# Gates and queries of the own tokens, projected with channels on the partitions

## The chip, the cores and the metric

The kernel runs on the 8 NeuronCores of one Trainium2 chip (cores 0 to 3 are one die, 4 to 7 the other). All cores run the same program on different data. The time is the device time of the slowest core in microseconds (us). A core has a matrix engine (TensorE: PE in the profile, with its weight loads as PEld), VectorE (DVE), ScalarE (ACT), GpSimd (POOL) and SyncE (SP), which here only issues transfers. Engines run on their own and meet at semaphores.

## The reference, cut to what matters

One layer of a decoder trunk. A normalised input `hn` (1024 tokens by 1024 channels) is multiplied by one wide matrix, whose columns are split among four token mixers and their gates:

```
u = hn @ w_in[l]
(ar, ak, av, aw, aa, ag, bq, bf, bi, bg, cq, ck, cv, cg, dx, dg, mg) = jnp.split(u, split_at, -1)
ya = _rwkv7(...) * jax.nn.silu(ag)
yb = _hgrn2(bq, bf, bi, ...) * jax.nn.silu(bg)
yc = _retention(cq, ck, cv, ...) * jax.nn.silu(cg)
yd = _rglru(dx, ...) * jax.nn.silu(dg)
merged = sum(sigmoid(mg)[:, :, b] * (branch_b @ w_branch[l, b]) for b in range(4))
h = h + gate * (merged @ w_out[l])
```

`ag`, `bg`, `cg`, `dg` and `bq` are 256 columns wide, `cq` is 128 wide: together 1408 columns, or 11 blocks of 128. Everything is in float32.

## The kernel before

Each core produces the output of its own 128 tokens and recomputes the history of the mixers over the 1024 tokens before and including them. So what only the own tokens need (the four gates, the two queries, the receptance `ar`, the merge gates `mg`) is projected for 128 tokens alone, from `hn_own` (channels on the partitions, 8 steps `k` of 128 channels, one extra column for the token before).

The matrix engine's order is one program written out. Its second half goes through eight chunks `i` of the RWKV mixer. A chunk is a chain of small products that alternates with VectorE: `rwkv_products` (turns at L1041, products at L1070), then `rwkv_inverse` with five levels (L1092, DVE L2136, L1106, DVE L2145 and L2146, and again). While VectorE works, the matrix engine is given pieces of other work by `fill(count, part)`; each piece ends at a `yield` of the generator `background()`. Before L1092 of each chunk three pieces are filled in, then one after each product of the chain.

The pieces are, in order: in chunk 1 the 16 pieces of `own_gates` (L785: 512 columns of weights; L787: 384 columns), in chunk 2 eight pieces for the columns of `cg` and `dg` (L796) and four of the receptance (L805), at the end of chunk 2 and in the chunks after it the 64 pieces of the merge gates (L851, two to a step). Their weights come from HBM as "slabs", one DMA each from SyncE's queue. From the eleventh slab on they share a ring of four places: the load of a slab waits until the slab four before it was used (semaphore `s_slab_used`).

Which operand stands still matters here. A product is `mm(out, stationary, moving)`. L785, L787, L796 and L851 hold `hn_own[:, k, 1:]` (128 channels by 128 tokens) still and stream the weights through, so the result has tokens on the partitions. L805 holds a 128 by 128 block of the weights still and streams 129 columns of `hn_own`, so the result has channels on the partitions:

```
last = mm(bank[3][:, j * (P + 1):(j + 1) * (P + 1)],
          w[:, 256 * (k % 4) + j * P:256 * (k % 4) + (j + 1) * P], hn_own[:, k, :], ...
```

The mixers want gates and queries with channels on the partitions. So the kernel before copies banks 0, 1 and 2 to the tile `own_tokens` (ACT, in `late(1)` and `early(2)`), the matrix engine turns its 11 blocks at L770 (`turn_own(0)`: 7 blocks, `turn_own(1)`: 4 blocks) into banks 2 and 3, and ACT copies the turned blocks to `own_channels`, with Silu for the gates (`turned_own` in `early(3)`). The turns are no pieces of their own: they stand in `background()` ahead of `merge_gates(1, 2)` and `merge_gates(2, 3)`, in the first three pieces of chunk 3, each behind waits of the matrix engine. `turn_own(1)` uses bank 2 again and so waits until ACT has copied the first half out.

A float32 product of the program appears in the trace as two weight loads and two matmuls (a turn as one of each), so 8 products of a line are 16 rows there.

Of the kernel before, what the change touches and what calls it, by code (L numbers as in the profile page):

```python
# [80 lines left out]
def build(nc, ins, out_d):  # L81
    x_d, w_mod_d, w_in_d, w_branch_d, w_out_d = (ins[n] for n in ("x", "w_mod", "w_in", "w_branch", "w_out"))
    with ExitStack() as ctx:
# [3 lines left out]
        def sem(name):  # L87
            return ctx.enter_context(nc.semaphore(name))
# [43 lines left out]
        s_own_turned = sem("own_turned")  # L132
# [3 lines left out]
        s_own_tm_ready = sem("own_tm_ready")  # L136
# [225 lines left out]
        own_tm = over("own_tokens", 2, 2)  # L362
# [98 lines left out]
        def _(sp):  # L461
# [57 lines left out]
            sp.wait_ge(s_own_ch_ready, 6)  # L519
# [49 lines left out]
        def _(pe):  # L569
# [208 lines left out]

            def own_gates():
# [3 lines left out]
                for k in range(KT):  # L783
                    w = use_slab(k)
                    mm(bank[0][:, :], hn_own[:, k, 1:], w[:, 0:512], start=(k == 0), stop=(k == KT - 1))  # L785
                    yield
                    mm(bank[1][:, 0:384], hn_own[:, k, 1:], w[:, 512:896], start=(k == 0), stop=(k == KT - 1))\  # L787
                        .then_inc(s_slab_used, 1)
                    yield

            def own_gates_and_receptance():

                pe.wait_ge(s_evac, 2 * len(BULK))
                for k in range(KT):
                    w = use_slab(CG_SLAB + k // 2)
                    last = mm(bank[2][:, :], hn_own[:, k, 1:], w[:, 512 * (k % 2):512 * (k % 2) + 512], start=(k == 0),  # L796
                              stop=(k == KT - 1))
# [14 lines left out]

            def turn_own(half):

                for n, blocks in enumerate((range(0, 4), range(4, 7)) if half == 0 else (range(7, NOWN),)):
                    turn_to(2 + n, lambda i: own_tm[:, i * P:(i + 1) * P], blocks, s_own_turned)
# [23 lines left out]
            def merge_gate(b, k):  # L840

                m = MERGE_ORDER.index(b)
                if k == 0 and m == 0:

                    pe.wait_ge(s_own_tm_ready, 2)
# [105 lines left out]
            def background():  # L951
# [17 lines left out]
                pe.wait_ge(s_own_tm_ready, 3)  # L969
                pe.wait_ge(s_own_ch_ready, 1)  # L970
                turn_own(0)
                yield from merge_gates(1, 2)
                pe.wait_ge(s_own_ch_ready, 5)
                turn_own(1)
                yield from merge_gates(2, 3)
# [5 lines left out]
                pe.wait_ge(s_own_ch_ready, 6)  # L981
# [279 lines left out]
        def _(act):  # L1261
# [154 lines left out]
            def turned_own(half):  # L1416

                act.wait_ge(s_own_turned, 2 * half + 1)
                if half == 0:
                    copy(own(AG, 2), tiles(bank[2][:, 0:256]), s_own_ch_ready, ACT.Silu)  # L1420
                    copy(own(BQ, 2), tiles(bank[2][:, 256:512]), s_own_ch_ready)
                    act.wait_ge(s_own_turned, 2)
# [909 lines left out]
```

## Time and profile before

| What | Value |
|---|---|
| median of three runs | 453.75 us (452.01 to 506.23) |
| the profiled execution, its time | 456.32 us |
| span of its slowest core (core 7) | 454.4 us |
| spans of the other cores | 448.3 to 452.5 us |
| PE busy | 430.6 us, 95% of the span |
| DVE busy | 302.6 us, 67% |
| ACT busy | 162.8 us, 36% |

All rows below are those of core 7, in us from the start of its span. The profile's busy time of PE counts the ends of pipelined matmuls as modelled, so a piece's cost is read from the start of its first matmul to the start of the next thing on PE.

### The profile page before, as it was taken

How to read it: one execution, taken by the hardware profiler on the slowest of the kernel's cores; microseconds unless marked ns; L12 is line 12 of the kernel's file. 1: busy time of each engine (PE TensorE's matmuls, PEld its weight loads, DVE VectorE, ACT ScalarE, POOL GpSimd, SP SyncE). 2: the span in 40 equal slices, each digit the busy share in tenths (PEclk: the TensorE clock that was granted, in tenths of full speed). 3: DMA queues.
4: the chain of work that ended last, by engine and by line, in shares of the span. 5: the costliest groups of instructions: out<-in, count | busy, mean ns of one | idle time of the engine just before them, and what ended most of it. 6: DMA issues, size and time to landing. Idle time of an engine off the chain costs nothing.

```text
span 454.4 us, 11958 instructions; the slowest of 8 cores (448.3 to 454.4 us)
## 1 busy us (share of the span) xinstructions
PE 430.6 (95%) x5230; PEld 304.9 (67%) x5230; DVE 302.6 (67%) x606; ACT 162.8 (36%) x286; POOL 55.6 (12%) x46
## 2 busy tenths in 40 slices
PE   5899999999999999989999999999999999999894
PEld 5898787888777579988955565555754554555453
DVE  0698973699996999937267464657367364588733
ACT  4733555411543619180221515053070270402111
POOL 0000021068423133513000000000000000000000
PEclk9899989999999999999999999999999999999897
DMA  7989961011113201061067877776155469558321
GB/s 211 294 258 261 290 175 46 0 26 45 51 43 102 61 23 46 25 155 58 4 161 180 231 197 217 173 203 206 52 158 163 115 180 270 161 170 206 94 71 46
DMA packets 35700, 61.66 MB, mean 136 GB/s; under 512 B 3520, under 2 KB 24256, under 8 KB 35648
## 3 DMA queue, kind: packets, MB, share of 16 engines
q1 hardware_dynamic: 34064, 55.59, 44.6%
q10 hardware_dynamic: 1584, 5.31, 3.9%
q8 instruction: 41, 0.67, 0.6%
q14 instruction: 11, 0.09, 0.1%
HBM read 60.36 MB, written 0.52 MB: 134 GB/s over the span
## 4 chain that ended last, share of the span: by engine, by line
PE 77%; DVE 10%; ACT 8%; DMA 3%; issue 1%; ACTq 0%; SPq 0%; DVEq 0%
PE bank L583 15%; PE bank L851 12%; PE bank L605 9%; PE bank L1258 3%; PE bank L866 3%; PE bank L1106 3%; PE bank L1092 2%; PE bank L659 2%; PE bank L668 2%; PE bank L663 2%; DVE slots L1616 2%; DMA merged<-in_w_mod 2%; PE bank L751 2%; DMA slots<-in_x 2%; PE bank L785 1%
## 5 line engine op out<-in xcount | busy, mean ns | idle before, releaser
L851 PE MATMUL bank<-slots,hn_own 128*128 128x512 f32 x128 | 68.9, 632 | 1.3 <-ACT merge_sig L1409 1.3
L583 PE MATMUL bank<-hn_hi,w_hi 128*128 128x512 f32 x96 | 39.0, 406 | 0.0
L583 PE MATMUL bank<-hn_hi,w_lo 128*128 128x512 f32 x96 | 38.0, 396 | 0.0
L605 PE MATMUL bank<-w_hi,hn_hi 128*128 128x256 f32 x128 | 38.0, 297 | 0.0
L583 PE MATMUL bank<-hn_lo,w_hi 128*128 128x512 f32 x96 | 38.0, 396 | 0.0
L1553 ACT ACTIVATE slots<-stage,tab 128x128 f32<-128x128 f32 x16 | 5.6, 394 | 86.7 <-DVE stage L2146 86.7
L605 PE MATMUL bank<-w_lo,hn_hi 128*128 128x256 f32 x128 | 36.4, 284 | 0.0
L605 PE MATMUL bank<-w_hi,hn_lo 128*128 128x256 f32 x128 | 36.3, 284 | 0.0
L558 POOL CAST w_hi<-w_raw 128x512 fp32r<-128x512 f32 x20 | 16.7, 836 | 156.9 <-PE bank L583 65.6
L560 POOL TENSOR_TENSOR w_lo<-w_raw,w_hi 128x512 fp32r<-128x512 f32 x20 | 34.9, 1743 | 1.6
L1359 ACT ACTIVATE slots<-bank 128x512 f32<-128x512 f32 x20 | 11.5, 597 | 55.2 <-PE bank L583 41.3
L1409 ACT ACTIVATE slots<-bank 128x256 f32<-128x256 f32 (+2 forms) x38 | 12.1, 343 | 43.8 <-PE bank L1127 17.6
L1092 PEld LDWEIGHTS bank<-stage 32*32 32x32 f32 x1024 | 11.0, 107 | 22.7 <-DVE stage L2146 12.2
L851 PEld LDWEIGHTS bank<-slots,hn_own 128*128 128x128 f32 x128 | 20.0, 188 | 9.2 <-issue 5.0
L605 PEld LDWEIGHTS bank<-w_hi,hn_hi 128*128 128x128 f32 x128 | 24.8, 194 | 0.8 <-issue 0.2
L1106 PEld LDWEIGHTS bank<-stage 32*32 32x32 f32 x1024 | 10.9, 107 | 21.3 <-DVE stage L2136 16.8
L605 PEld LDWEIGHTS bank<-w_lo,hn_hi 128*128 128x128 f32 x128 | 24.8, 194 | 0.2 <-issue 0.2
L605 PEld LDWEIGHTS bank<-w_hi,hn_lo 128*128 128x128 f32 x128 | 24.8, 194 | 0.0
L2145 DVE TENSOR_TENSOR stage<-stage,bank 128x128 f32<-128x128 f32 x32 | 9.2, 287 | 22.6 <-PE bank L1106 22.0
L2136 DVE TENSOR_TENSOR stage<-bank,tab 128x128 f32<-128x128 f32 x32 | 9.3, 291 | 21.5 <-PE bank L1092 21.0
L2117 DVE TENSOR_TENSOR stage<-bank,tab 128x128 f32<-128x128 f32 x16 | 4.7, 292 | 26.5 <-PE bank L1070 26.2
L583 PEld LDWEIGHTS bank<-hn_hi,w_hi 128*128 128x128 f32 x96 | 18.0, 188 | 6.2 <-issue 2.0
(327 smaller groups left out, 934.4 us busy)
## 6 DMA issues: line engine op xcount, KB each, us to landing
slots<-in_w_in SPq DMA_DIRECT2D x32, 512.0 KB, 4.8
slots<-in_w_mod SPq DMA_DIRECT2D x32, 256.0 KB, 7.0
w_raw<-in_w_in SPq DMA_DIRECT2D x20, 256.0 KB, 3.2
slots<-in_x SPq DMA_DIRECT2D x9, 512.0 KB, 9.2
slots<-in_w_branch SPq DMA_DIRECT2D x8, 512.0 KB, 4.1
slots<-in_w_out SPq DMA_DIRECT2D x5, 512.0 KB, 5.5
w_raw<-in_w_in SPq DMA_DIRECT2D x4, 512.0 KB, 9.3
slots<-in_w_in SPq DMA_DIRECT2D x16, 128.0 KB, 3.3
```

What stands on the lines that cost most here:

```text
L558: nc.gpsimd.tensor_copy(w_hi[p][:, :, :], w_raw[p][:, :, :]).then_inc(s_pool_step, 1)
L560: nc.gpsimd.tensor_tensor(w_lo[p][:, :, :], w_raw[p][:, :, :], w_hi[p][:, :, :].bitcast(F32), ALU.subtract).then_inc(s_w_lo_ready, 1)
L583: last = mm(bank[banks[n]][:, :], w[p][:, k4, :], h[:, k, n * HALF:(n + 1) * HALF], start=(p == 0 and k4 == 0 and q == 0), stop=(p == 1 an ...
L605: last = mm(bank[i // 2][:, cs], h[:, 2 * g + kk, i * P:(i + 1) * P], values(w[p])[:, kk, :], start=(g == 0 and kk == 0 and q == 0 and i % ...
L851: last = mm(bank[n][:, :], hn_own[:, k, 1:], w[:, n * HALF:(n + 1) * HALF], start=(k == 0), stop=(k == KT - 1))
L866: last = mm(bank[banks[n]][:, :], y_all[:, b, k, :], w[:, n * HALF:(n + 1) * HALF], start=(k == 0), stop=(k == 1))
L1092: last = mm(bank[5][r, 32 * h:32 * h + 32], m13(h)[r, c0:c0 + 32], Td[r, h, :], start=True, stop=True, tile_position=(32 * q, 32 * q))
L1106: last = mm(bank[6][r, 32 * h:32 * h + 32], v_lev[r, h, :], Ud[r, h, :], start=True, stop=True, tile_position=(32 * q, 32 * q))
L1258: last = mm(o, merged_ch[:, k, :], w[:, cs], start=(k == 0), stop=(k == KT - 1))
L1359: nc.scalar.activation(slot(PROJ[BULK[bi]])[:, halves(n)], bank[banks[n]][:, :], ACT.Copy)\
L1409: nc.scalar.activation(dst, src, func).then_inc(s, 1)
L2136: nc.vector.tensor_tensor(v_lev, v_new, level, MUL).then_inc(s_a_v_ready, 1)
```

## The change

The 11 blocks are projected the way the receptance already is: a 128 by 128 block of weights is held still and the 128 own tokens are streamed. A product of 512 columns becomes four of 128, one of 384 becomes three. The pieces, the slabs and the banks stay. The results come out with channels on the partitions; ACT copies them straight to `own_channels` where it copied them to `own_tokens`, and in chunk 3 it applies Silu to the three groups of gates in place. The turns, `own_tokens`, the two semaphores and the waits of the matrix engine for them are gone. Waits on `s_own_ch_ready` count anew: four copies (three of banks 0 to 2, one of the receptance), then three Silu.

```diff
-            sp.wait_ge(s_own_ch_ready, 6)
+            sp.wait_ge(s_own_ch_ready, 4)
             sp.dma_start(gate_bias, ...)
...
+            def own_blocks(o, w, k, count):
+
+                for c in range(count):
+                    last = mm(bank[o][:, c * P:(c + 1) * P], w[:, c * P:(c + 1) * P], hn_own[:, k, 1:],
+                              start=(k == 0 and c == 0), stop=(k == KT - 1), skip_group_check=True)
+                return last
             def own_gates():
                 for k in range(KT):
                     w = use_slab(k)
-                    mm(bank[0][:, :], hn_own[:, k, 1:], w[:, 0:512], start=(k == 0), stop=(k == KT - 1))
+                    own_blocks(0, w, k, 4)
                     yield
-                    mm(bank[1][:, 0:384], hn_own[:, k, 1:], w[:, 512:896], start=(k == 0), stop=(k == KT - 1))\
-                        .then_inc(s_slab_used, 1)
+                    own_blocks(1, w[:, 512:896], k, 3).then_inc(s_slab_used, 1)
                     yield
             def own_gates_and_receptance():
...
-                    last = mm(bank[2][:, :], hn_own[:, k, 1:], w[:, 512 * (k % 2):512 * (k % 2) + 512], start=(k == 0),
-                              stop=(k == KT - 1))
+                    last = own_blocks(2, w[:, 512 * (k % 2):512 * (k % 2) + 512], k, 4)
...
             def merge_gate(b, k):
...
-                    pe.wait_ge(s_own_tm_ready, 2)
+                    pe.wait_ge(s_own_ch_ready, 2)
...
             def background():
...
                 yield "late 2"
-                pe.wait_ge(s_own_tm_ready, 3)
-                pe.wait_ge(s_own_ch_ready, 1)
-                turn_own(0)
-                yield from merge_gates(1, 2)
-                pe.wait_ge(s_own_ch_ready, 5)
-                turn_own(1)
-                yield from merge_gates(2, 3)
+                yield from merge_gates(1, 3)
                 yield from merge_gates(3, 6)
...
-            def turned_own(half):
-                act.wait_ge(s_own_turned, 2 * half + 1)
-                if half == 0:
-                    copy(own(AG, 2), tiles(bank[2][:, 0:256]), s_own_ch_ready, ACT.Silu)
-                    copy(own(BQ, 2), tiles(bank[2][:, 256:512]), s_own_ch_ready)
-                    act.wait_ge(s_own_turned, 2)
-                    copy(own(BG, 2), tiles(bank[3][:, 0:256]), s_own_ch_ready, ACT.Silu)
-                    copy(own(CQ), tiles(bank[3][:, 256:384]), s_own_ch_ready)
-                else:
-                    copy(own(CG, 4), tiles(bank[2][:, :]), s_own_ch_ready, ACT.Silu)
+            def own_silu():
+                act.wait_ge(s_own_ch_ready, 4)
+                for ct, n in ((AG, 2), (BG, 2), (CG, 4)):
+                    copy(own(ct, n), own(ct, n), s_own_ch_ready, ACT.Silu)
...
-                    copy(own_tm[:, 896:1408], bank[2][:, :], s_own_tm_ready)
+                    copy(own(CG, 4), tiles(bank[2][:, :]), s_own_ch_ready)
                 if i == 3:
-                    turned_own(0)
-                    turned_own(1)
+                    own_silu()
...
-                    copy(own_tm[:, 0:512], bank[0][:, :], s_own_tm_ready)
-                    copy(own_tm[:, 512:896], bank[1][:, 0:384], s_own_tm_ready)
+                    copy(own(AG, 4), tiles(bank[0][:, :]), s_own_ch_ready)
+                    copy(own(BG, 3), tiles(bank[1][:, 0:384]), s_own_ch_ready)
...
             def receptance():
-                dve.wait_ge(s_own_ch_ready, 6)
+                dve.wait_ge(s_own_ch_ready, 7)
...
             def hgrn_exponents():
-                dve.wait_ge(s_own_ch_ready, 6)
+                dve.wait_ge(s_own_ch_ready, 4)
```

The matrix engine's order at the start of chunk 1, the first place where `own_gates` stands. Before:

```order
L1070 MATMUL bank<-stage 64x64 x16
L785 MATMUL bank<-slots,hn_own 128x512
L787 MATMUL bank<-slots,hn_own 128x384
L785 MATMUL bank<-slots,hn_own 128x512
L1092 MATMUL bank<-stage 32x32 x16
L787 MATMUL bank<-slots,hn_own 128x384
```

And with the change (line numbers are lower by a few: L1061 is the former L1070, L1083 the former L1092, L779 the new `own_blocks`):

```order
L1061 MATMUL bank<-stage 64x64 x16
L779 MATMUL bank<-hn_own,slots 128x128 x11
L1083 MATMUL bank<-stage 32x32 x16
L779 MATMUL bank<-hn_own,slots 128x128 x3
L1097 MATMUL bank<-stage 32x32 x16
```

The same pieces stand at the same places of the chain; each is cut into blocks.

The start of chunk 3 on the matrix engine, with the waits of each row. Before:

```order
L1070 MATMUL bank<-stage 64x64 x16
L770 MATMUL bank<-tab,own_tokens 128x128 [waits own_ch_ready,own_tm_ready]
L770 MATMUL bank<-tab,own_tokens 128x128 x6
L851 MATMUL bank<-slots,hn_own 128x512 [waits slab_landed1]
L851 MATMUL bank<-slots,hn_own 128x512
L770 MATMUL bank<-tab,own_tokens 128x128 [waits own_ch_ready]
L770 MATMUL bank<-tab,own_tokens 128x128 x3
L851 MATMUL bank<-slots,hn_own 128x512 [waits slab_landed2]
L1092 MATMUL bank<-stage 32x32 [waits a_x_ready,a_tm_ready]
```

And with the change (L848 is the former L851):

```order
L1061 MATMUL bank<-stage 64x64 x16
L848 MATMUL bank<-slots,hn_own 128x512 x3
L1083 MATMUL bank<-stage 32x32 x16
```

The eleven turns and their waits are gone from between L1070 and L1092; the three merge pieces are left.

ScalarE's order in `early(3)`. Before, and with the change:

```order
L1409 ACTIVATE own_channels<-bank 128x256 [waits own_turned]
L1409 ACTIVATE own_channels<-bank 128x256
L1409 ACTIVATE own_channels<-bank 128x256 [waits own_turned]
L1409 ACTIVATE own_channels<-bank 128x128
L1409 ACTIVATE own_channels<-bank 128x512 [waits own_turned]
```

```order
L1400 ACTIVATE own_channels<-own_channels 128x256 [waits own_ch_ready]
L1400 ACTIVATE own_channels<-own_channels 128x256
L1400 ACTIVATE own_channels<-own_channels 128x512
```

Five activations that waited for the turns become three that wait only for copies of ACT's own.

## Rows read from the trace of the kernel before

**Rows 1.** The page: busy time of the engines; shares of the chain that ended last.

```profile
PE 430.6 (95%) x5230; PEld 304.9 (67%) x5230; DVE 302.6 (67%) x606; ACT 162.8 (36%) x286; POOL 55.6 (12%) x46
...
PE 77%; DVE 10%; ACT 8%; DMA 3%; issue 1%; ACTq 0%; SPq 0%; DVEq 0%
```

**Rows 2.** Stage 276.3 to 301: busy of PE, PEld, DVE, ACT, POOL; clock, DMA, GB/s.

```profile
276.30:301.00 24.70, 24.08 (x463) 13.25 (x462) 14.02 (x41) 6.48 (x16) 0.00 (x0) 1.00 0.78 208
```

**Rows 3.** Timeline of PE (start, duration, line, count): three pieces ahead of L1092, chunks 1 and 2.

```profile
229.71 1.12 PE L785 MATMUL bank<-slots,hn_own 128*128 128x512 f32 x2
...
232.31 0.45 PE L1092 MATMUL bank<-stage 32*32 32x32 f32 x32
...
253.98 2.84 PE L796 MATMUL bank<-slab,hn_own 128*128 128x512 f32 x6
256.75 0.45 PE L1092 MATMUL bank<-stage 32*32 32x32 f32 x32
```

**Rows 4.** Timeline of PE: single wide pieces inside the chain, 384 and 512 columns.

```profile
243.75 0.91 PE L787 MATMUL bank<-slab,hn_own 128*128 128x384 f32 x2
244.59 0.45 PE L1106 MATMUL bank<-stage 32*32 32x32 f32 x32
...
258.96 1.13 PE L796 MATMUL bank<-slots,hn_own 128*128 128x512 f32 x2
260.01 0.45 PE L1092 MATMUL bank<-stage 32*32 32x32 f32 x32
```

**Rows 5.** Timeline: one receptance piece, weight blocks standing, four products of 129 columns.

```profile
265.94 0.97 PEld L805 LDWEIGHTS bank<-hn_own,slots 128*128 128x128 f32 x8
265.94 1.16 PE L805 MATMUL bank<-hn_own,slots 128*128 128x129 f32 x8
267.03 0.45 PE L1092 MATMUL bank<-stage 32*32 32x32 f32 x32
```

**Rows 6.** Instructions of L805: durations in ns, min/median/max, first and last start.

```profile
L805 PEld LDWEIGHTS bank<-hn_own,slots x32: 186/192/193, 265.9 to 271.8; 128*128 128x128 f32 x32
L805 PE MATMUL bank<-hn_own,slots x32: 272/275/378, 265.9 to 271.9; 128*128 128x129 f32 x32
```

**Rows 7.** Timeline of all engines at the start of chunk 3.

```profile
277.93 0.98 PE L770 MATMUL bank<-tab,own_tokens 128*128 128x128 f32 x7
...
278.75 1.88 PE L851 MATMUL bank<-slots,hn_own 128*128 128x512 f32 x4
...
279.68 0.72 DVE L2126 TENSOR_TENSOR stage<-bank,tab 128x256 f32<-128x256 f32 x2
280.10 1.10 ACT L1409 ACTIVATE own_channels<-bank 128x256 f32<-128x256 f32 x4
...
281.25 0.66 PE L770 MATMUL bank<-tab,own_tokens 128*128 128x128 f32 x4 [0.62 <-ACT own_channels L1409]
...
281.75 1.02 PE L851 MATMUL bank<-slots,hn_own 128*128 128x512 f32 x2
281.94 0.60 ACT L1409 ACTIVATE own_channels<-bank 128x512 f32<-128x512 f32 x1 [0.74 <-PE bank L770]
...
282.70 0.45 PE L1092 MATMUL bank<-stage 32*32 32x32 f32 x32
```

**Rows 8.** Timeline of PE: pieces of own_gates after which the chain made PE wait.

```profile
237.60 0.45 PE L1106 MATMUL bank<-stage 32*32 32x32 f32 x32 [0.28 <-DVE stage L2136]
...
240.89 0.45 PE L1106 MATMUL bank<-stage 32*32 32x32 f32 x32 [0.54 <-DVE stage L2136]
```

**Rows 9.** SyncE's issues, the use of the slab issued at 276.53, landing of all L515 loads.

```profile
276.53 0.33 SPq L515 DMA_DIRECT2D slots<-in_w_in  x1
...
288.53 1.09 SPq L520 DMA_DIRECT2D gate_bias<-in_b_gate  x1
...
288.44 1.13 PE L851 MATMUL bank<-slots,hn_own 128*128 128x512 f32 x2
...
DMA to landing us min/median/max: 2.4/4.4/8.0
```

More of the change, by code:

```diff
@@ L131, in build @@
         s_rot_done = sem("rot_done")
-        s_own_turned = sem("own_turned")
         s_ret_kv_done = sem("ret_kv_done")
@@ L135, in build @@
         s_ret_q_turned = sem("ret_q_turned")
-        s_own_tm_ready = sem("own_tm_ready")
         s_sig_ready = sem("sig_ready")
@@ L361, in build @@
         r_mixed = own_ch[:, NOWN + 3:NOWN + 5, :]
-        own_tm = over("own_tokens", 2, 2)
         sig = [over(f"merge_sig{i}", (2, 3, 17, 18)[i]) for i in range(4)]
@@ L811, in own_gates_and_receptance @@
                         yield
-            def turn_own(half):
-                for n, blocks in enumerate((range(0, 4), range(4, 7)) if half == 0 else (range(7, NOWN),)):
-                    turn_to(2 + n, lambda i: own_tm[:, i * P:(i + 1) * P], blocks, s_own_turned)
             def turn_keys(src, done):
@@ L980, in background @@
                 yield from merge_gates(8, 9)
-                pe.wait_ge(s_own_ch_ready, 6)
+                pe.wait_ge(s_own_ch_ready, 4)
                 turn_keys(PROJ[CK], s_kz_turned)
```

## The prediction

> **What bounds the kernel now.** I read the page first: the matrix engine is busy 95% of the span, and 77% of the chain that ended last lies on it [rows 1]. The reader should see in this that work taken off PE counts and work taken off ACT (36% busy) or DVE does not, unless PE waits for it. But a mean says little about a stage, so I went on to the stages that the change touches, chunks 1 to 3 of the second half (228 to 301 us), and read there with the view by windows what PE has left: in the stage from 276.3 to 301 it is busy 24.08 of 24.70 us, at a granted clock of 1.00, which is 2.4 GHz, and the transfers stand at 0.78 [rows 2]. So PE sets the pace here too, and supply has some room. Third, the timeline of PE. What counts is the distance from the start of a piece to the start of the next thing on PE, since a busy time holds the end of a pipelined matmul as modelled. It shows pieces followed by the chain without a gap [rows 4], and a few after which the chain made PE wait [rows 8]. The place at which PE is held longest by what is to be removed is the start of chunk 3 [rows 7].
>
> **What the narrow blocks cost.** A piece of 512 columns inside the chain takes 260.01 - 258.96 = 1.05 us, one of 384 columns 244.59 - 243.75 = 0.84 us [rows 4]. The new form is in the kernel already: the receptance holds weight blocks still and streams 129 columns. Four such products take 267.03 - 265.94 = 1.09 us [rows 5], one column more each than the new blocks. So a piece of 512 grows by 0.04 us. For three blocks I need the step: the eight matmuls of that piece last 1.16 us; the first is recorded with 378 ns, the longest, and the usual one with 275 [rows 6], so seven steps take 1.16 - 0.378 = 0.78 us, 0.112 us each. One block less is two steps less: 1.09 - 0.22 = 0.87 us, 0.03 more than 0.84. There are 16 pieces of 512 (8 of L785, 8 of L796) and 8 of 384 (L787): 16 x 0.04 + 8 x 0.03 = 0.88 us. Some of it lies beside a wait: after two of the pieces of 384 PE waited 0.28 and 0.54 us for DVE [rows 8], so their 0.03 costs nothing there (if that cover went, 0.06 us). I take +0.8 us.
>
> The bounds: below, nothing, since four times 128 columns are 512 columns. Above, the load of each block is not hidden and paces the stream: 186 to 193 ns for each load [rows 6], 0.19 us for each of 2 x 88 = 176 loads, 33.4 us, against the present stream of 16 x 0.86 + 8 x 0.69 = 19.3 us (three pieces of 512 in a row take 256.75 - 253.98 = 2.77 us, that is two further pieces in 2.77 - 1.05 = 1.72 us, 0.86 each; 512, 384 and 512 take 232.31 - 229.71 = 2.60, which leaves 0.69 for 384 [rows 3]). That would be +14.1 us. I stay at the low end, because rows 5 are this operation, on this operand, in this stage: the loads there last 0.19 us each and yet follow one another so closely that eight end within 0.97 us; they lie beside the matmuls.
>
> A rule speaks against the change here. The Trainium skill, in TensorE: Matmul & The Clock Gate, section on the back-to-back issue gap, says that in a stream of load and matmul pairs a product of 128 columns takes about 81 ns and one of 512 about 131 ns, so that four narrow ones cost 2.5 times the wide one. Worked out from its figures, an estimate: each of the 176 narrow passes would take 0.43 x 81 / 131 = 0.27 us, 46.8 us in all, and the sum below would be 26 us above the present time where mine is 1.2 below. The trace disagrees: a wide pass takes 0.43 us (half of 0.86) and a narrow one 0.112, so four narrow ones cost 1.04 times the wide one [rows 3, 5, 6].
>
> **What the removed turns give back.** At the start of chunk 3, PE has three merge pieces to do between L1070 and L1092. It does seven turns first (277.93 to 278.75), two pieces, waits 0.62 us for ACT, does four turns (281.25 to 281.75) and the third piece; L1092 starts at 282.70, so from the first turn to it are 4.77 us [rows 7]. Three pieces of the same form take 2.77 us in chunk 2, between the same two lines [rows 3]. With the turns gone L1092 comes at 277.93 + 2.77 = 280.70: **-2.00 us**. What is late next is DVE: L1092 needs its L2126, which ends at 279.68 + 0.72 = 280.40 [rows 7] and does not wait for anything removed. So PE is still the later by 0.3, and the saving can grow to at most 2.3. At least, it is the time of the turns themselves, 0.82 + 0.50 = 1.32 us, if some other wait took the place of the 0.62.
>
> **What moves on other engines.** ACT: three copies from the banks keep their place and size; only their target differs. In chunk 3 five activations (1.10 and 0.60 us, the last ending at 282.54 [rows 7]) become three Silu in place, behind nothing but ACT's own copies. ACT's next work belongs to the end of the chain in this chunk, some products after L1092, so this costs and gains nothing; if that cover were gone it would be below 1 us, and a gain. DVE reads the gates first in chunk 4, well after. SyncE: gate_bias was issued at 288.53 [rows 9], six microseconds after the sixth own_channels was ready, since the slab loads ahead of it in the queue wait for merge pieces; the lower count moves nothing. No DMA is added or dropped. Slabs of merge weights are wanted earlier than now: the third by up to 2 us, and so on. The tightest that I found is the fifth, issued at 276.53, used at 288.44, and so at 286.44 with the change; at the longest landing of any slab, 8.0 us, it is there at 284.53, with 1.9 us to spare [rows 9].
>
> **Sum.** -2.0 + 0.8 = -1.2 us. On the profiled execution, 456.32 us (span 454.4), that is 455.1 (span 453.2). This execution is 2.6 us above the median of the runs shown, 453.75; so for the median I say **452.5 us**. Everything after chunk 3 hangs on PE's own progress, the slabs too, so I see nothing that gives the gain back.
>
> **Rivals.** (1) The gain is taken back: PE comes to the merge pieces 2 us earlier and stands there, because a slab or DVE is late, and only the dearer blocks are left. Time: 453.75 + 0.8 = 454.6. For it speaks that the transfers are at 0.78 in this stage [rows 2] and that DVE is only 0.3 us ahead of PE at L1092 [rows 7]; against it the 1.9 us to spare at the fifth slab. Chance 0.20. (2) Slower: the loads of the blocks pace the 24 projection pieces of chunks 1 and 2, so the stream costs 14.1 us more and the time is 453.75 - 2.0 + 14.1 = 465.9. It makes the kernel 2% (9.1 us) slower from a step of (19.3 + 2.0 + 9.1) / 176 = 0.173 us on, against 0.112 measured at the receptance. For it: 88 products are five and a half times the receptance's 16, and these weights come from places of which only some were read as a standing operand before. Against it: rows 5. Chance 0.05. It is the mechanism behind the Trainium skill's rule above, whose figures would make it dearer still.
>
> My forecast gets 0.72, with its own range from -2.3 + 0 to -1.3 + 0.9: 451.4 to 453.4. The last 0.03 is for what I did not think of, 0.01 of it on the fast side beyond 2% and 0.02 within.
>
> **Range and chances.** The forecast's ends and rival 1 give 451.4 to 454.6; the executions shown scatter from 1.7 below to 2.6 above the median, which the new median shares. So 449.8 to 456.5. Faster by over 2% (about what a measurement of this kernel tells from no change; below 444.7): 0.01. Slower by over 2% (above 462.8): 0.05, rival 2. Within: 0.94.
>
> **What would show it.** In the changed profile a piece of four blocks should take 1.09 us and one of three 0.87 from its start to the next group, with loads under 0.12 us apart; if they are 0.17 or more apart, rival 2 holds. In chunk 3 three merge pieces should stand between L1070's and L1092's successors with 2.8 us in all; if L1092's successor waits for DVE or a slab there, the saving is smaller. Nowhere in chunks 3 and 4 should PE wait for a transfer. The span from the start of chunk 1 to chunk 4 should shrink by 1.2 us; if it does and the time does not, the difference is scatter.

## The result, and the profile after

The changed kernel takes 458.41 us (median of 457.15 to 497.41); the ratio to the kernel before is **1.0116, 95% interval 1.0082 to 1.015**. The forecast was 452.5 us and a range of 449.8 to 456.5: a change within 2%, as said, but on the wrong side and outside the range. (In the executions near 500 us, of both kernels, one die ran at a lower granted clock; ratios leave out such executions and any over 1.5% above the fastest of their kernel, medians do not.)

The profiled execution takes 459.19 us. Its page, with the lines that answer to [rows 1] and the queue of instructions (packets, MB, share), and the span and clock of each core:

```profile
PE 429.2 (94%) x5347; PEld 314.2 (69%) x5347; DVE 302.4 (66%) x606; ACT 162.2 (35%) x284; POOL 53.9 (12%) x46
...
q8 instruction: 42, 0.69, 0.6%
...
PE 77%; DVE 8%; ACT 5%; DMA 4%; SPq 3%; issue 2%; ACTq 0%; DVEq 0%
```

```profile
core 0: 455.1 us, clock 0.986
core 1: 447.2 us, clock 0.995
core 2: 457.3 us, clock 0.984
core 3: 448.2 us, clock 0.995
core 4: 451.3 us, clock 0.994
core 5: 446.5 us, clock 0.992
core 6: 448.3 us, clock 0.992
core 7: 448.3 us, clock 0.995
```

The busy time of PE on this page is 1.4 us lower than before, but that is luck: core 2 spent a part of it at half the clock, as will be seen. The middle over the eight cores went from 426.0 to 424.9 us. Five cores are at 446.5 to 448.3 us; in the profiled execution before none was below 448.3. Three are not: 0, 2 and 4. The time is that of the slowest core, so the question is what happened on core 2.

**The pieces came out as forecast.** Timeline of PE, core 2, chunk 1 (L1061, L1083, L1097 are the former L1070, L1092, L1106):

```profile
229.60 0.94 PE L779 MATMUL bank<-hn_own,slots 128*128 128x128 f32 x6
230.47 0.45 PE L1097 MATMUL bank<-stage 32*32 32x32 f32 x32
...
231.23 1.16 PE L779 MATMUL bank<-hn_own,slots 128*128 128x128 f32 x8
232.32 0.45 PE L1083 MATMUL bank<-stage 32*32 32x32 f32 x32
```

Four blocks take 232.32 - 231.23 = 1.09 us, three 230.47 - 229.60 = 0.87. And the three merge pieces at the start of chunk 3, core 2:

```profile
275.38 2.84 PE L848 MATMUL bank<-slots,hn_own 128*128 128x512 f32 x6
...
278.15 0.45 PE L1083 MATMUL bank<-stage 32*32 32x32 f32 x32
```

That is 2.77 us where 4.77 stood [rows 7]. Both terms of the sum are there in the single pieces.

**Then PE stands with nothing to wait for.** Timeline of PE, core 2, some microseconds later (in brackets the idle time before the row and what ended it):

```profile
283.51 0.26 PE L1097 MATMUL bank<-stage 32*32 32x32 f32 x8
285.30 0.39 PE L1097 MATMUL bank<-stage 32*32 32x32 f32 x24 [1.53 <-issue]
285.62 1.12 PE L848 MATMUL bank<-slots,hn_own 128*128 128x512 f32 x2
286.68 0.45 PE L1083 MATMUL bank<-stage 32*32 32x32 f32 x32
287.06 1.12 PE L848 MATMUL bank<-slots,hn_own 128*128 128x512 f32 x2
288.12 0.45 PE L1097 MATMUL bank<-stage 32*32 32x32 f32 x32
288.50 0.45 PE L1141 MATMUL bank<-stage,slots 64*64 64x64 f32 x8
288.88 1.13 PE L848 MATMUL bank<-slots,hn_own 128*128 128x512 f32 x2
289.93 0.43 PE L1083 MATMUL bank<-stage 32*32 32x32 f32 x26
292.69 0.26 PE L1083 MATMUL bank<-stage 32*32 32x32 f32 x6 [2.32 <-issue]
292.88 0.48 PE L1156 MATMUL bank<-slots,stage 64*64 64x64 f32 x4
...
293.98 2.07 PE L848 MATMUL bank<-slots,hn_own 128*128 128x512 f32 x2
295.98 0.65 PE L1097 MATMUL bank<-stage 32*32 32x32 f32 x32
```

Three things are to be seen. The stands fall into the middle of a group of 32 equal products (after 8 of them, then after 26), where no semaphore is waited for; the releaser is "issue", that is none. Between the two stand 24 + 2 + 32 + 2 + 32 + 8 + 2 + 26 = 128 matmuls, each with its weight load: 256 instructions of PE. And after the second the wide pieces take 2.07 us instead of 1.12. The view by windows names that (us; busy and count of PE, PEld, DVE, ACT, POOL; granted clock; DMA share; GB/s):

```profile
293.00:302.50 9.50, 9.50 (x100) 4.67 (x102) 2.22 (x8) 0.69 (x2) 0.00 (x0) 0.50 0.19 57
```

Granted clock 0.50, that is 1.2 GHz, throughout these 9.5 us, behind an engine that had worked for 5.07 us of the 7.39 between the two stands' ends and then stood for 2.32. (On core 4 a stand of 2.60 us, at 291.32, slowed the wide pieces too, but the one at 296.54 took 1.12 us again.)

What PE was waiting for stands in the view of the DMA queues of core 2, first from 285.3 to 290.2, then from 290.2 to 291.3 (packets, MB, share of the 16 engines' time):

```profile
q1 hardware_dynamic: 254, 0.95, 87.6%
```

```profile
q1 hardware_dynamic: 69, 0.25, 81.1%
q8 instruction: 1, 0.02, 5.0%
```

q8 carries instructions, 0.69 MB in 42 packets over the run, so 16 KB each. They are PE's: cut into blocks of 256, PE's instructions have 42 borders here and 41 in the kernel before, on every core as many as q8 has packets. From 285.3, when PE entered the block of 256 that it was to leave at 290.37, no packet of q8 moved for five microseconds, while q1 (slabs, and gate_bias issued at 283.98) held the engines at 87.6%. The packet ran from 290.31 to 291.19, and PE went on at 292.69. The Trainium skill, in Runtime: NRT & Kernel Launch, section on instruction fetch mechanics, says that an engine's instructions are refilled in blocks of 16 KiB, 256 instructions, over a DMA queue of its own while the block before is executed, and that crossing a border is "mostly hidden". The size agrees with the 128 pairs counted above; the hiding does not: this border cost 2.32 us, and the clock behind it more.

Is it always so? The 17 traces of this document, of eight cores each, hold 183 stands of PE over 0.35 us without a releaser after the first 30 us. Counting PE's instructions from the start, all 183 stand at the same place of a block of 256, to within one instruction, and each ended 1.0 to 1.6 us after a packet of q8 had ended.

**The account of core 2.** One distance holds the whole change: from the first L1061 of chunk 1 to the first of chunk 4. Before, on core 7, and after, on core 7:

```profile
229.08 0.69 PE L1070 MATMUL bank<-stage 64*64 64x64 f32 x32
...
302.54 0.69 PE L1070 MATMUL bank<-stage 64*64 64x64 f32 x32
```

```profile
225.36 0.69 PE L1061 MATMUL bank<-stage 64*64 64x64 f32 x32
...
298.21 0.69 PE L1061 MATMUL bank<-stage 64*64 64x64 f32 x32
```

73.46 us became 72.85 there. Over the eight cores it was 73.27 to 73.93 before (middle 73.37) and is 72.85 to 81.13 after; on core 2 it is 306.74 - 225.94 = 80.80. Core 7 passed both borders of core 2 without a stand and at the full clock, and so shows what core 2 lost there:

```profile
283.72 0.45 PE L1097 MATMUL bank<-stage 32*32 32x32 f32 x32
284.11 1.12 PE L848 MATMUL bank<-slots,hn_own 128*128 128x512 f32 x2
...
288.42 0.45 PE L1083 MATMUL bank<-stage 32*32 32x32 f32 x32
288.80 0.34 PE L1156 MATMUL bank<-slots,stage 64*64 64x64 f32 x4
```

From the first group to the wide piece behind it core 7 takes 0.39 us and core 2 285.62 - 283.51 = 2.11; from the second group to L1156 it is 0.38 against 292.88 - 289.93 = 2.95. From there to chunk 4 core 7 takes 298.21 - 288.80 = 9.41 us and core 2, for the most part at half the clock, 306.74 - 292.88 = 13.86. So the two stands cost 1.72 + 2.57 = 4.29 us and the clock 4.45, together 8.74. Without them core 2 would have taken 80.80 - 8.74 = 72.06 us, 1.31 less than the middle of before: the forecast gain lies under the loss.

The same chunk by chunk, where nothing else came between: chunk 1 went from 24.28 to 24.57 us on every core, chunk 2 from 23.76 to 24.02 on the quickest, chunk 3 from 25.23 to 23.24 on core 7. The narrow blocks cost 0.55 us and the turns gave back 1.99. (Core 7 as a whole shows less because it lost 1.0 us in chunk 2, part of it in a stand of 0.35 at 258.10.)

### The profile page after: what moved, and what is told of

It is laid out like the page before. It is cut to its first block, busy times and chain, and to the rows that moved or that the text cites. A ratio compares the mean times of both kernels' runs of the same rounds, so it can differ in the third digit from the quotient of the medians.

```text
span 457.3 us, 12189 instructions; the slowest of 8 cores (446.5 to 457.3 us)
## 1 busy us (share of the span) xinstructions
PE 429.2 (94%) x5347; PEld 314.2 (69%) x5347; DVE 302.4 (66%) x606; ACT 162.2 (35%) x284; POOL 53.9 (12%) x46
## 4 chain that ended last, share of the span: by engine, by line
PE 77%; DVE 8%; ACT 5%; DMA 4%; SPq 3%; issue 2%; ACTq 0%; DVEq 0%
PE bank L580 15%; PE bank L848 13%; PE bank L602 9%; DMA slots<-in_w_mod 4%; PE bank L779 3%; PE bank L1249 3%; PE bank L863 3%; PE bank L1097 3%; PE bank L1083 2%; PE bank L656 2%; PE bank L665 2%; PE bank L660 2%; DVE slots L1600 2%; PE bank L748 2%; SPq L471 1%
## 5 line engine op out<-in xcount | busy, mean ns | idle before, releaser
L848 PE MATMUL bank<-slots,hn_own 128*128 128x512 f32 x128 | 71.8, 657 | 1.2 <-ACT merge_sig L1400 1.2
L557 POOL TENSOR_TENSOR w_lo<-w_raw,w_hi 128x512 fp32r<-128x512 f32 x20 | 32.7, 1635 | 1.6
L848 PEld LDWEIGHTS bank<-slots,hn_own 128*128 128x128 f32 x128 | 20.8, 195 | 9.8 <-issue 5.4
L1097 PEld LDWEIGHTS bank<-stage 32*32 32x32 f32 x1024 | 11.3, 108 | 20.7 <-DVE stage L2120 12.3
L1083 PEld LDWEIGHTS bank<-stage 32*32 32x32 f32 x1024 | 11.1, 107 | 20.7 <-issue 9.3
```

What stands on the lines that cost most here:

```text
L557: nc.gpsimd.tensor_tensor(w_lo[p][:, :, :], w_raw[p][:, :, :], w_hi[p][:, :, :].bitcast(F32), ALU.subtract).then_inc(s_w_lo_ready, 1)
L848: last = mm(bank[n][:, :], hn_own[:, k, 1:], w[:, n * HALF:(n + 1) * HALF], start=(k == 0), stop=(k == KT - 1))
L1083: last = mm(bank[5][r, 32 * h:32 * h + 32], m13(h)[r, c0:c0 + 32], Td[r, h, :], start=True, stop=True, tile_position=(32 * q, 32 * q))
L1097: last = mm(bank[6][r, 32 * h:32 * h + 32], v_lev[r, h, :], Ud[r, h, :], start=True, stop=True, tile_position=(32 * q, 32 * q))
```

## The experiments

Theory **F**: PE fetches its instructions in blocks of 256; a fetch is late where dense loads are under way, and PE stands if the block before it is executed sooner than the next arrives. The change moves the borders (it adds 64 products, 256 instructions, and drops 11 turns, 22 instructions) and brings PE and the loads of chunk 3 closer together. Rivals: **D**, the earlier loads alone do it, wherever the borders lie; **W** and **N**, the narrow blocks themselves. In the table the stretch is that from chunk 1 to chunk 4, over the cores of the profiled execution; the third column has the longest stand without a releaser between 275 and 300 us, and the number of cores with one over 0.35. Medians belong to their own sessions, in which the kernel before had 452.16 (a_pad64 to a_gb), 454.34 (a_again to b_gb), 452.2 (a_pad224, a_gb_pad224_2), 452.3 (the runs with 24) and 453.64 us (the thin ones).

| kernel | median us | stand, cores | stretch, us | ratio to before (95%) |
|---|---|---|---|---|
| before | 453.75 | none | 73.27 to 73.93 | |
| changed | 458.41 | 2.87, 7 | 72.85 to 81.13 | 1.0116 (1.0082 to 1.015) |
| a_pad64 | 453.85 | none | 71.98 to 78.90 | 1.0026 (1.0 to 1.0051) |
| a_pad128 | 453.45 | none | 71.82 to 73.40 | 1.003 (1.0004 to 1.0055) |
| b_pad224 | 452.08 | none | 73.26 to 74.07 | 1.0003 (0.9983 to 1.0023) |
| a_gb | 452.76 | 1.25, 3 | 72.13 to 74.68 | 1.0012 (0.9978 to 1.0047) |
| a_again | 461.31 | 2.32, 5 | 72.35 to 82.78 | 1.0101 (1.0059 to 1.0143) |
| a_wide | 458.16 | 3.15, 6 | 71.98 to 80.56 | 1.0056 (1.0016 to 1.0095) |
| a_gb_pad224 | 452.99 | 0.43, 4 | 71.82 to 73.70 | 0.9971 (0.9947 to 0.9996) |
| b_gb | 454.43 | 0.46, 1 | 73.27 to 74.29 | 1.0016 (0.9997 to 1.0036) |
| a_pad224 | 454.95 | 3.32, 6 | 72.10 to 81.46 | 1.0007 (0.9978 to 1.0036) |
| a_gb_pad224_2 | 451.46 | 1.23, 5 | 71.85 to 73.26 | 0.9978 (0.9955 to 1.0001) |
| a_pad24 | 455.69 | 2.61, 7 | 71.94 to 78.83 | 1.0064 (1.0045 to 1.0082) |
| a_gb_pad24 | 455.00 | 2.82, 6 | 72.25 to 79.84 | 1.0059 (1.0038 to 1.008) |
| a_pad24_thin | 454.31 | 1.12, 5 | 72.50 to 76.69 | 1.001 (0.9985 to 1.0034) |
| a_gb_thin | 454.61 | 0.40, 1 | 71.82 to 77.19 | 1.0027 (1.0 to 1.0055) |
| b_thin | 454.90 | none | 73.27 to 74.40 | 1.0023 (1.0004 to 1.0043) |

### Moving the borders of the changed kernel: a_pad64, a_pad128

```diff
             warm(20)
+            pad(16)        # 32 in a_pad128
...
+            def pad(count):
+                for z in range(count):
+                    q = z % 4
+                    r = slice(32 * q, 32 * q + 32)
+                    mm(bank[6][r, P:P + 32], ident[r, 32 * q:32 * q + 32], ident[r, 0:32], start=True, stop=True, ...)
```

A product is four instructions, so these move every later border by 64 and 128 instructions.

> Theory F (instruction fetch): PE's instructions arrive in blocks of 256 (16 KB, queue q8); the fetch of a block begins when PE enters the block ahead of it, and PE stands when that transfer waits behind bulk loads for longer than PE needs for its block. The change adds 234 rows to PE's program and so moves every block border after the projections; two short blocks (5.4 and 4.8 us) now lie at 278 and 284 us, where loads are dense. This kernel adds 64 rows of tiny products (16 of 32 by 32) in a gap at the start where PE waits for DVE anyway, which moves the borders by 64 rows: the blocks there become 6.7 and 5.3 us long, at 275 and 282. F expects no stand above 1 us of PE in 275 to 300 us on any core, the slowest core at 449 to 452 and the time at 451 to 454, 0.99 to 1.00 of the kernel before. Rival D (the transfers themselves: slabs and the bias row of the gate asked for earlier, whatever the borders) expects stands of 1.5 to 3 us as with the change, time 457 to 459. Rival W (the narrow blocks cost what they cost in chunks 1 and 2) expects 457 to 459 and no stands needed for it.

> As the kernel with 64 rows, with 128 rows of filling (half a block). The blocks near the dense loads are then 6.3 us at 280 and 5.4 us at 287. F expects no stand above 1 us, time 451 to 454; D and W expect 457 to 459.

The stands at 282 to 293 us are gone on all eight cores of both, though work was added and every load was left in its place. D falls as far as it leaves the borders out. The times are in F's range, but both kernels are some 0.003 slower than before, where F had at most 1.00 for a_pad64. What is lost now is lost at other borders: in a_pad64 on core 2 at 270 us, after which a receptance piece takes 274.46 - 272.44 = 2.02 us instead of 1.09 [rows 5],

```profile
270.21 0.25 PE L1105 MATMUL bank<-stage 32*32 32x32 f32 x5 [1.89 <-issue]
...
272.44 2.09 PE L815 MATMUL bank<-hn_own,slots 128*128 128x129 f32 x8
274.46 0.44 PE L1123 MATMUL bank<-stage 32*32 32x32 f32 x16
```

and in a_pad128 on every core for 1 to 2 us at 355 to 360 us, among products so small that a block of 256 is soon done (the kernel before stands there too, on seven cores, for 0.4 to 0.9 us).

### The same borders in the kernel before: b_pad224

The kernel before with `pad(56)`, 224 instructions: from chunk 3 on its borders lie within 10 of the changed kernel's.

> The kernel before, with 224 rows of filling in the same gap and nothing else changed. Its blocks then are 5.4 us at 283 and 4.8 us at 288, as short as those that the change has at 278 and 284. F expects stands of 1 to 3 us there on some cores and a time of 456 to 460, 1.005 to 1.015 of the kernel before. D and W expect the time of the kernel before within 0.2%.

F's number was missed: 452.08 us and no stand. The view of the queues says why. Core 2 enters a block at 284.1; from 284.3 to 285.1, and then from 285.1 to 286.6:

```profile
q1 hardware_dynamic: 3, 0.01, 39.3%
```

```profile
q1 hardware_dynamic: 33, 0.14, 54.3%
q8 instruction: 1, 0.02, 5.8%
```

The border falls into a gap between two loads, and the fetch is through 2.5 us after it. So the place of the borders alone does not do it either.

### No narrow block at all: a_wide, beside the changed kernel again: a_again

```diff
-                    own_blocks(0, w, k, 4)
+                    mm(bank[0][:, :], hn_own[:, k, 1:], w[:, 0:512], start=(k == 0), stop=(k == KT - 1))
...
```

and likewise for the two other pieces.

> The changed kernel itself once more, beside the other runs of this call, as their measure. Theory F (PE's own instructions come late, in blocks of 256, where dense transfers stand in their way): 456 to 460 us, 1.008 to 1.015 of the kernel before; on two to four cores PE stands 1.5 to 3 us at 282 to 293 us with no releaser, 256 instructions of PE apart. Were the slowdown a matter of one session, the ratio would be within 0.997 to 1.003.

> The changed kernel with the 24 pieces projected as before, in products of 512 and 384 columns, and no turns: the gates and queries come out in the wrong layout. It has 22 instructions of PE fewer than the kernel before and 256 fewer than the changed one, so the borders of the blocks of 256 lie at the same instructions of chunk 3 and after as in the changed kernel. Theory F: the stands of the changed kernel come back at about 282 and 290 us on some cores, 1 to 3 us each, and the time is 454 to 459 us although 0.8 us of narrow blocks and all added instructions are gone. Theory N (the narrow blocks themselves, by their 256 added instructions in chunks 1 and 2, do it): no stands, and the prediction's -2.0 us is seen whole: 450 to 451 us, 0.994 to 0.997 of before.

This is the sharpest of the runs. a_wide has less work than either kernel and none of the new products, and yet it is slower than before. It has exactly one block of 256 fewer than the changed kernel, so its borders in chunk 3 cut the same groups at the same product. Core 4:

```profile
284.35 0.39 PE L1092 MATMUL bank<-stage 32*32 32x32 f32 x24 [0.48 <-issue]
...
291.74 0.30 PE L1078 MATMUL bank<-stage 32*32 32x32 f32 x6 [2.32 <-issue]
...
293.07 2.07 PE L843 MATMUL bank<-slots,hn_own 128*128 128x512 f32 x2
```

Again 8 and 24, 26 and 6, the same 2.32 us and the same 2.07. N and W fall: it is not what the narrow products cost. On the three cores without a long stand the stretch is 71.98 to 72.07 us, 1.3 to 1.4 below the middle of before and not 2.0; on two of them 0.5 us of the rest is a wait for DVE at 257 us. Not all that a_wide loses is lost to instructions: on seven cores PE waited 0.3 to 1.4 us for DVE there, and DVE for a gate row from HBM; in the kernel before it was 0.2 and 0.5 us, on two cores. a_again gives 1.0101, with stands of 0.46 and 2.32 us on core 6: the slowdown is no matter of one session, while the cores that it falls on change. Fewer stood long than expected: besides core 6 four had 0.68 to 1.23 us at 283 to 292 us.

### The loads thinned: a_gb, its control b_gb, and a_gb_thin

```diff
             load_slabs(0, MG_SLAB[MERGE_ORDER[1], 0])
-            sp.wait_ge(s_own_ch_ready, 4)
-            sp.dma_start(gate_bias, ...)
             load_slabs(MG_SLAB[MERGE_ORDER[1], 0], OUT_W_FROM)
...
+            sp.wait_ge(s_own_ch_ready, 4)
+            sp.dma_start(gate_bias, ...)
             sp.wait_ge(s_a_ends_ready, NT)
```

gate_bias (512 KB, in packets of 4 KB, no smaller than those of the slabs) is used at 425 us; here it is issued at 402 instead of 284. In b_gb the count stays 6.

> The change, with the load of the bias row of the gate (512 KB in small packets, issued at 284 us) moved in SyncE's queue to the place ahead of the load of the own tokens' x, some 100 us later. F expects the first short block still to be late (stand of 0.3 to 1.7 us at 283), the second, fetched while that load runs, less or not at all; time 452 to 456. D expects all stands gone, time 451 to 453. W expects 457 to 459.

> The kernel before with the load of gate_bias issued later alone, the control for that edit. Theory F: no border of the kernel before is late between 275 and 300 us, so nothing is gained there: 0.998 to 1.002. If the later load is a gain of its own (less traffic beside the gate rows, whatever the instructions do): below 0.997.

a_gb has the borders of the changed kernel, instruction for instruction. Of the second stand, the one behind gate_bias, nothing over 0.35 us is left on any core; the first, ahead of which gate_bias was not yet loading, is left on three. Core 2:

```profile
285.85 0.39 PE L1097 MATMUL bank<-stage 32*32 32x32 f32 x24 [1.25 <-issue]
...
290.48 0.45 PE L1083 MATMUL bank<-stage 32*32 32x32 f32 x32
```

The group of 32 at 290.48 is whole, and the clock stayed. In b_gb hardly anything was late (0.46 us on one core) and nothing is gained. In a_gb itself six cores waited 0.3 to 1.0 us for DVE and its gate row at 257 us, so its time does not show the stands alone. a_gb_thin takes away, on top, most of what loads ahead of the first stand, the gate rows 4 and 5 (1 MB on ScalarE's queue; the gate is then computed from old rows):

```diff
+                    n = 8 if k == 4 else P
-                    act.dma_start(gate_w[z % 2], w_mod_d[0, z * P:(z + 1) * P, 2 * D:3 * D]) ...
+                    act.dma_start(gate_w[z % 2][0:n], w_mod_d[0, z * P:z * P + n, 2 * D:3 * D]) ...
```

> The changed kernel with its own borders, gate_bias put off, and gate rows 4 and 5 loaded on 8 partitions only. Theory F: the first stand, which the later gate_bias had left at 283 to 286 us on three cores, goes as well: no stand over 0.6 us between 275 and 300 us, the stretch from chunk 1 to chunk 4 71.6 to 73.0 us on all cores, 0.994 to 0.998 of before. If not: 1.000 to 1.004 as without it.

Now the first stand is gone too; the longest between 275 and 300 us is 0.40, on one core. At the same borders each of the two stands goes with the load that ran ahead of it. F's time was missed all the same, 1.0027 for 0.994 to 0.998, and so was its stretch: cores 2, 5, 6 and 7 of this execution stood 0.6 to 2.2 us at a border at 260 to 266 us, beside loads that were left as they were.

### Both moved: a_gb_pad224, a_pad224, a_gb_pad224_2

The changed kernel with `pad(56)` and gate_bias later; with `pad(56)` alone; and the first once more.

> The changed kernel with the load of gate_bias issued later, as in the run before of that form, and 56 products of 32 by 32 more at the very start (224 instructions of PE), which move the borders to where no fetch should be late. Theory F: no stand over 0.5 us at a border on any core from 200 us on, spans 446 to 449 us on all cores, and 450 to 452 us, 0.994 to 0.999 of before: the prediction's -1.2 us. Rival D (only the time of the load counts, not the borders): as the form without the 56 products, 452.8 us, 1.000 to 1.003, with stands of 1 us at 283 to 286 left on two cores.

> The changed kernel with 56 products of 32 by 32 more at the very start and nothing else (gate_bias is loaded where it was): are the borders alone enough? Theory F: 224 instructions put the borders of chunk 3 within 10 instructions of those of the kernel before, whose blocks between 278 and 300 us last 5 to 7 us; a fetch there may wait 3 to 4 us, so stands stay at 0 to 0.6 us and the time is 452 to 454 us in a session where before is 453: 0.996 to 1.001. If the earlier loads decide whatever the borders: stands of 1 to 3 us at 283 to 292 us as in the changed kernel, 1.005 to 1.015.

> The changed kernel with gate_bias loaded later and the 56 products, once more, to see whether it is faster than the kernel before in a second session. Theory F: as before, 0.995 to 0.999, spans of 446 to 449 us, the stretch from chunk 1 to chunk 4 between 71.8 and 73.7 us. If the first result was scatter: 0.999 to 1.003.

The first is the version that beats both kernels: 0.9971 (0.9947 to 0.9996), and 0.9978 (0.9955 to 1.0001) in another session, 1.3 and 1.0 us under the kernel before, which is about the 1.2 that the prediction had summed. Spans are 446.2 to 449.0 and 444.8 to 448.1 us. Stands of 0.4 to 1.2 us are left on some cores, so the expected half microsecond was exceeded. What the 56 products add to the later gate_bias is not settled, since the intervals of a_gb and of these two overlap.

The expectation of a_pad224 has an error: 234 + 224 = 458 is 54 short of two blocks, so its borders are not those of the kernel before; against the changed kernel they lie 32 instructions later. gate_bias was issued at 283.98 on core 6, and

```profile
289.45 0.28 PE L1164 MATMUL bank<-slots,stage 64*64 64x64 f32 x2
293.05 0.36 PE L1165 MATMUL bank<-stage 64*64 64x64 f32 x1 [3.32 <-issue]
```

while a_gb_pad224, at the same borders without that load, has 0.43 us at most: the second pair, beside a_gb, in which the load alone was moved. Each of the two traces is one execution. That of a_pad224 took 458.41 us, one of three from 457.25 up that its ratio of 1.0007 does not count, so the ratio says nothing of these stands and does not speak for F.

### The borders of the kernel before, with the loads of the changed one: a_pad24, a_gb_pad24, a_pad24_thin, b_thin

`pad(6)`: 24 instructions, with the 234 of the change 258. This is what a_pad224 had been meant to be.

> The changed kernel with 6 products of 32 by 32 more at the very start: 24 instructions. With the 234 that the change adds these are 258, so from chunk 3 on the borders lie within 2 instructions of those of the kernel before, which the run with 56 such products did not reach (234 + 224 = 458, 54 short of two blocks). All loads stay where the change has them, 1.2 to 2 us earlier. Theory F, with the borders as the larger part: the blocks between 278 and 300 us last 5.5 to 6.9 us as in the kernel before, so stands there are 0 to 0.8 us, and the time is 0.996 to 1.002 of before. If the earlier loads are the larger part: stands of 1 to 3 us between 278 and 293 us on two cores or more, and 1.005 to 1.015.

> The same with the load of gate_bias put off as well. Theory F: no stand over 0.8 us between 278 and 300 us on any core, and 0.995 to 0.999 of before, like the run with 56 products and the later load. If it is more than 1.002, a border elsewhere has become the late one: stands of over 1 us at other places would show it.

Both missed the number of F, and clearly: 1.0064 and 1.0059. Core 4 of a_pad24:

```profile
283.45 0.28 PE L1165 MATMUL bank<-stage 64*64 64x64 f32 x2
286.34 0.37 PE L1165 MATMUL bank<-stage 64*64 64x64 f32 x2 [2.61 <-issue]
286.63 2.07 PE L856 MATMUL bank<-slots,hn_own 128*128 128x512 f32 x2
```

In the kernel before PE passes this border, to within two instructions, without a stand. What differs is when the fetch is asked for. The packets of q8, counted against the blocks of 256, start 0 to 3.2 us after PE entered the block there, and 3.1 to 6.9 us after it here. Most of the turns and the wait of 0.62 us [rows 7] had stood just ahead of the border at which that fetch is asked for; without them PE comes to it up to 2 us earlier, in a dense run of loads (gate rows and two or three slabs). gate_bias is not among these, so moving it does not help here: a_gb_pad24, without that load, still stands up to 2.82 us.

> The changed kernel with 24 instructions more at the start, as before, and of the gate rows 4 and 5 only 8 of 128 partitions loaded (the gate is then computed from old rows). Theory F, with the loads as the larger part: no stand over 0.8 us at 280 to 287 us on any core, where there were 1.1 to 2.6 us on seven; 0.995 to 1.000 of before instead of 1.0064. If the slabs alone are enough: stands of 1 to 2.5 us left on three cores or more and 1.004 to 1.008.

> The kernel before with gate rows 4 and 5 loaded on 8 partitions only: the control. Theory F: no fetch was late there at 275 to 300 us, so 0.998 to 1.001 and a stretch of 73.2 to 73.9 us. If fewer loads are a gain by themselves, say by the slabs landing earlier: below 0.997.

Without most of the gate rows the stands at that border fall from 1.1 to 2.6 us on seven cores to 0.4 to 1.1 on five, and the ratio from 1.0064 to 1.001: a part, not all; the slabs do the rest, or so I argue, since they were not thinned. The control gains nothing (1.0023, slightly more than the 1.001 expected).

**What follows.** Shown: PE stands at borders of its blocks, for a fetch that is late behind bulk loads; the same border is late or not with a load moved (a_gb, a_gb_thin, a_gb_pad224), and the same loads hit or miss with the borders moved (a_pad64, a_pad128). The extra instructions of the narrow blocks are not needed for it: taking out the turns is enough (a_wide). Borders and schedule cross in four kernels: with the borders of before (to two instructions), PE does not stand at 275 to 300 us in the kernel before and stands for up to 2.61 us in a_pad24; with those of the change (to ten), it does not stand over 0.35 in b_pad224 and stands for up to 2.87 in the changed kernel. Both that stand are without the turns. F as I had first put it, with the place of the borders as the larger part, fell with a_pad24. **Open:** why a fetch waits while q1 and ScalarE's queue are dense, in the DMA engines or at the memory; and why a core stands in one execution and not in the next, beyond that loads land at other times there. Each trace is of one execution, so "gone on all cores" holds for that execution, and the ratios have to speak for the rest.

## Why the prediction was wrong

- *What bounds the kernel* held: PE, on every core.
- *The narrow blocks*: 1.09 and 0.87 us a piece, as worked out from the receptance; over chunks 1 and 2 they cost 0.55 us where the sum has 0.8. The rule weighed there, of the Trainium skill's TensorE: Matmul & The Clock Gate, back-to-back issue gap, would have made a piece of four blocks 8 x 0.27 = 2.2 us; the trace has 1.09. Rival 2 fell.
- *The removed turns*: 2.77 us in chunk 3, as forecast, without a wait for DVE or a slab. Rival 1, in its form, fell: PE did stand in chunk 3, but neither for a slab nor for DVE, and for longer than it priced.
- *Other engines*: the three Silu held nobody up, and the lower count on gate_bias moved nothing by itself; its issue follows the slab ahead of it in the queue. But that slab is asked for when PE has used another, so gate_bias left 57.8 to 59.0 us after the start of chunk 1 instead of 59.3 to 59.9. I had costed earlier transfers only by whether they would be in time, not by what they would be in the way of.
- **The step that failed** is the last of the sum: "I see nothing that gives the gain back", and in the costing, "No DMA is added or dropped". PE's instructions are loads too, one to 256: q8 has 41 packets before and 42 after. I counted the change by the time that products take on the array and by nothing else; that its 234 instructions move every later border, and that PE without the turns asks for a block up to 2 us earlier in the run of loads, was not in the sum. "Nowhere in chunks 3 and 4 should PE wait for a transfer" was the check that would show it, and it did: PE waited for its own instructions.
- The sum of -1.2 us was near for what it covered: 0.55 - 1.99 = -1.44 us chunk by chunk, and in both sessions of a_gb_pad224, where no core stands long, the time is 1.0 to 1.3 us under that of before. What it left out is, on core 2, 4.29 us for two stands and 4.45 us at half the clock, and the slowest core is the time.
- The range: by its own terms it runs from 451.4 - 1.7 = 449.7 to 454.6 + 2.6 = 457.2, not to 456.5; 458.41 is outside either. Of the chances the result falls to the 0.02 for what was not thought of.
- The sign was there to be read. The chain of [rows 1] has 1% "issue", and every core of the kernel before has a stand of the same kind, 0.4 to 0.9 us long, seven of them among the small products at 355 to 360 us. I took them for nothing. Core 7:

```profile
359.71 0.22 PE L922 MATMUL bank<-own_channels,slots 64*32 64x32 f32 x2 [0.54 <-issue]
```

## What to carry to other kernels

Beside the time of what a change adds or takes away on a busy engine, count its instructions and ask which transfers it brings together: an engine that runs ahead by 2 us fetches its own program among other loads. A stand in the middle of equal instructions, with no releaser and at a fixed count (here 256) from the last, is such a fetch; a few instructions at the start whose results nobody reads and a load that nobody needs yet, put off, are two cheap tests, and each can move the stand elsewhere rather than end it. And where eight cores run the same program, one per cent on the slowest says little until the cores are looked at one by one.

## What the runs showed of the hardware

- A block of 256 instructions took PE 5.07 us here (285.30 to 290.37), and its successor came 7.39 us after PE had entered it, while q1 held 81 to 88% of the DMA engines; in a gap between loads the same was through in 2.5 us.
- A stand can cost more than itself: after 1.53 us the wide pieces still took 1.12 us, after 2.32 us they took 2.07, at a granted clock of 0.50 through the 9.5 us looked at, and the stretch behind the stand took 4.45 us longer than on a core at full clock.
- The block that PE is about to enter is fetched while it works through the one before it, and where it came late PE went on 1.0 to 1.6 us after the packet's end (183 stands in 17 traces).
